# A hybrid decoder step: all attention gate units first, then its eight projections, with the parts of y beside them

**Trace summary.** One profiled execution on the slowest core, in us unless ns is written; L12 is line 12 of the kernel. 1 busy time (PEld: TensorE's weight loads), 2 busy tenths in 40 slices (PEclk: granted clock), 3 DMA queues, 4 the chain that ended last, 5 costly groups with the idle time before them and its releaser, 6 DMA issues.

```text
span 1141.0 us, 22371 instructions
## 1 busy us (share of the span) xinstructions
PE 1044.9 (92%) x8834; PEld 990.3 (87%) x8834; DVE 687.6 (60%) x1082; ACT 528.9 (46%) x1266; POOL 235.9 (21%) x293
## 2 busy tenths in 40 slices
PE   3999898898988999868999999999998999699998
PEld 2999788888888898758998998998998999599998
DVE  6867574656566491365676777776754567833432
ACT  5335465555645542014546556546444766621210
POOL 0312121323232000000221121211210789400000
PEclk9999999999999999567999999999999999799999
DMA  9543443445420373461345433552566989243221
GB/s 361 222 176 112 189 159 125 149 167 185 185 89 25 103 258 130 132 219 49 118 167 223 188 157 164 202 215 93 226 237 259 369 327 386 99 149 112 75 103 48
DMA packets 30313, 198.31 MB, mean 174 GB/s; under 512 B 4537, under 2 KB 6809, under 8 KB 20705
## 3 DMA queue, kind: packets, MB, share of 16 engines
q1 hardware_dynamic: 25712, 183.35, 42.6%
q0 software_dynamic: 4496, 13.54, 3.1%
HBM read 180.16 MB, written 104.70 MB: 250 GB/s over the span
## 4 chain that ended last, share of the span: by engine, by line
PE 63%; DVE 15%; ACT 11%; issue 6%; DMA 3%; SPq 0%; POOL 0%; DVEq 0%; ACTq 0%; POOLq 0%
PE bank L667 35%; PE bank L701 8%; PE bank L714 4%; ACT wH L1221 4%; DVE cacc L1624 2%; PE bank L889 2%; PE bank L843 2%; ACT Sx L1385 1%; DMA w_raw<-in_weights 1%; PE bank L981 1%; PE bank L963 1%; DVE yL L2029 1%; DMA slot<-in_state_ssm 1%; PE bank L955 1%; PE bank L790 1%
## 5 line engine op out<-in xcount | busy, mean ns | idle before, releaser
L667 PE MATMUL bank<-xH,wH 128*128 128x260 f32 x976 | 206.7, 293 | 9.7 <-DVEq L1547 7.6
L1603 DVE TENSOR_TENSOR wL<-w_raw,wH 128x2048 fp32r<-128x2048 f32 (+1 forms) x63 | 145.5, 2310 | 116.0 <-ACT wH L1221 114.7
L667 PE MATMUL bank<-xH,wL 128*128 128x260 f32 x976 | 198.1, 285 | 0.0
L667 PE MATMUL bank<-xL,wH 128*128 128x260 f32 x976 | 197.6, 284 | 0.0
L667 PEld LDWEIGHTS bank<-xH,wH 128*128 128x128 f32 x976 | 152.0, 191 | 17.5 <-issue 14.9
L1221 ACT CAST wH<-w_raw 128x2048 fp32r<-128x2048 f32 (+1 forms) x63 | 119.0, 1889 | 95.7 <-PE bank L667 82.4
L701 PE MATMUL bank<-wH,xH 128*128 128x256 f32 x480 | 144.4, 301 | 18.3 <-DVEq L1547 11.4
L667 PEld LDWEIGHTS bank<-xH,wL 128*128 128x128 f32 x976 | 152.0, 190 | 0.0
L667 PEld LDWEIGHTS bank<-xL,wH 128*128 128x128 f32 x976 | 151.9, 190 | 0.0
L701 PE MATMUL bank<-wL,xH 128*128 128x256 f32 x480 | 138.7, 289 | 0.0
L701 PE MATMUL bank<-wH,xL 128*128 128x256 f32 x480 | 138.4, 288 | 0.0
(11 more groups left out here) (290 smaller groups left out, 2113.8 us busy)
## 6 DMA issues: line engine op xcount, KB each, us to landing
w_raw<-in_weights SPq DMA_DIRECT2D x62, 1024.0 KB, 5.2
out_kvs<-in_cache SPq DMA_DIRECT2D x16, 2044.0 KB, 10.8
ring<-in_cache SPq DMA_DIRECT2D x48, 256.0 KB, 3.0
slot<-in_state_ssm SPq DMA_DIRECT2D x16, 512.0 KB, 6.4
out_ssm_s<-slot POOLq DMA_DIRECT2D x16, 512.0 KB, 6.8
out_kvs<-in_cache SPq DMA_DIRECT2D x8, 508.0 KB, 6.6
out_kvp<-st POOLq DMA_DIRECT2D x18, 128.0 KB, 3.7
out_kvp<-vv POOLq DMA_DIRECT2D x18, 128.0 KB, 5.2
```

The lines of the kernel that those rows point to most:

```text
L667: mm = pe.matmul(bk[hf].tile[:, 0:HALF], wslot(w, i)[:, k, s * P:(s + 1) * P], x[:, k, hf * HALF:(hf + 1) * HALF], start=(k == 0 and n == ...
L1603: TT(wL[:, i % 2, 0:k * n], raw[:, i % 2, 0:k * n], wH[:, i % 2, 0:k * n].bitcast(F32), ALU.subtract)\
```

**Old kernel.**

| | us |
|---|---|
| median of three runs | 1147.65 |
| lowest and highest | 1141.65, 1148.06 |
| profiled execution, own time | 1142.77 |
| profiled execution, span | 1141.0 |

**Computes.**

```python
    y = yg.reshape(b, t, D_SSD) * ssd_norm_w.astype(F32)      # gated, group-normalised scan output
    br_ssd = (y.astype(x.dtype) @ w_ssd_br).astype(F32)       # 2048 -> 1024
    ...
    o = o.reshape(b, t, D_ATT) * jax.nn.silu(z_att.astype(F32))
    br_att = (o.astype(x.dtype) @ w_att_br).astype(F32)       # 512 -> 1024
    mix = jax.nn.sigmoid(g_ssd.astype(F32)) * br_ssd + jax.nn.sigmoid(g_att.astype(F32)) * br_att
    out = x + mix.astype(x.dtype) @ w_out
```

**Patch.** The weight items and the beats are put in another order: ga 0 to 3, then ba 0 and ba 1, in place of ga 0, ga 1, ba 0, ga 2, ga 3, ba 1. The parts of y, which stood four to a beat in beats 14 to 17 (the last gate unit and the first three units of ba 1), stand two to a beat in beats 11 to 18 (the eight units of ba). `sfinal` stays with the last three units of ba 1, and `sread` of state u with beat u.

```diff
     items += [("gs", j) for j in range(4)]
-    for j in range(2):
-        items += [("ga", 2 * j), ("ga", 2 * j + 1), ("ba", j)]
+    items += [("ga", j) for j in range(4)] + [("ba", j) for j in range(2)]
     items += [("bs", j) for j in range(KD)]
...
     rest = [("gs", 2, 1), ("gs", 3, 0), ("gs", 3, 1)]
-    for j in range(2):
-        rest += [("ga", 2 * j + half, unit) for half in range(2) for unit in range(2)]
-        rest += [("ba", j, unit) for unit in range(4)]
+    rest += [("ga", j, unit) for j in range(4) for unit in range(2)]
+    rest += [("ba", j, unit) for j in range(2) for unit in range(4)]
     for beat, (kind, j, unit) in enumerate(rest):
...
         out.append(use)
-        left = len(rest) - 1 - beat
-        if left <= 4:
-            out += [("parts", u) for u in range(4 * (4 - left), 4 * (5 - left)) if u < UNITS]
+        at = beat - (len(rest) - KD)
+        if at >= 0:
+            out += [("parts", u) for u in range(2 * at, 2 * at + 2)]
```

**Outcome.** Slower: a run takes 0.58% more time than it did.

The median rises from 1147.04 us (1141.35 to 1153.61, 20 runs) to 1154.07 us (1149.98 to 1157.04, 20 runs). The ratio is 1.0058, with a 95% interval from 1.0039 to 1.0077: about 7 us slower. The profiled execution after has a span of 1152.9 us, 11.9 more than the one before. The two traces differ by more than the medians because the one before is a short execution: it took 1142.77 us, 4.3 less than its median, and the one after took 1154.77, 0.7 more than its median.

The account below looks back on a forecast made before the run. VectorE was taken to bound the kernel: cast 2, splits 4.6, state reads 12.9, parts 16.2, merges 8.0, small operations 2.9, together 46.6 us after about 953, put bs near 999.6; hence 1147.5 us, range 1139 to 1156.

Parts of the forecast that it names:

- VectorE bounds this stretch, not TensorE: Between the last gate unit and bs, VectorE's ordered work sets the time, while TensorE has some 18 us idle or slow.
- The last gate unit ends near 953: Gate matmuls before state group 3's spread: 528 in either order, so the last gate unit ends 16 us sooner.
- 46.6 us of VectorE's work to bs: VectorE's listed operations from the last gate unit's end to bs, putting bs near 999.6, half a microsecond later.
- the small operations of the sample rows: A term of VectorE's work before bs: nine small operations, 2.9 us.
- the sixteen parts, put at 1.01 us each: A term of VectorE's work before bs: sixteen parts of y at 1.01 us, 16.2 us in all.
- The two splits, put at 4.6: A term of VectorE's work before bs: two weight splits, 4.6 us together.
- The cast of the first weight item with its wait, put at 2: A term of VectorE's work before bs: about 2 us for the cast.
- The strongest slow way, to 1160 us: Thin stretch before bs: lower TensorE clock doubles each ba unit's 2.9 us, VectorE waits; 1160 us. Slower by over 1%: 0.16.
- Parts that meet less of GpSimd's work: Fast side, at y's parts: they could cost 0.6 instead of 1.01 us each and save about 6 us.
- the 1% held most likely: Whole kernel: a change in time within 1% was given a chance of 0.69.

**Why the prediction was wrong.**

The main cause of the 7 us: the scan projection bs waits for the sixteen parts, the VectorE subtractions that make y's low parts. The new order sets five pairs of them beside GpSimd's work on the sample states, and a VectorE subtraction with both inputs in SBUF stands still while GpSimd's operations read there: a part then lasts up to 2.92 us instead of 0.68. The sixteen parts took 15.2 us before and 22.4 after. The last two weight splits ahead of bs (the subtractions that make a weight item's low half) took 4.6 us before and 7.2 after.

Four other kernels show it. With the parts alone moved behind all state reads, the kernel took 1147.51 us, level with before (ratio 0.9996, 0.9966 to 1.0026). With GpSimd's two state operations cut to an eighth, the old order took 1142.21 and the new one 1141.42: with the collisions nearly gone (parts 10.3 and 11.8 us) the change is neutral. With fills in place of these operations in the new order, which write but read nothing, GpSimd was busy for 42.96 of 90 us against 42.17 with the operations, no part lasted over 0.694 us, and the kernel took 1140.01.

- *VectorE bounds this stretch, not TensorE.* Right. From 960 to 1000 us VectorE is busy 9.3 to 9.6 of every 10 us after the change, TensorE 4.0 to 8.4.
- *The last gate unit ends near 953, since 528 matmuls stand before it in both orders.* Right: 951.99.
- *From there 46.6 us of VectorE's work to bs, so bs at 999.6 and no change in time.* This is the step that failed; it measured 57.5 (951.99 to 1009.51). The list of operations was right (the small operations of the sample rows are ten, not nine, but take the 2.9 us that it gave them), and three durations were wrong. The largest is the sixteen parts, put at 1.01 us each, 16.2: they measured 22.4, 6.2 more. (Neighbouring parts overlap a little, so the group that the 1.01 came from had occupied 15.2 us, not 16.2.) The 1.01 was the mean of a group in which most parts lasted 0.68 and a few up to 2.87; it was carried over as if it were a property of the instruction. The spread was in the trace of before. Its row, and that of after (duration in ns: shortest, median, longest):

```profile
L2029 DVE TENSOR_TENSOR yL<-ygn,yH x16: 678/685/2867, 971.5 to 996.3; 128x512 fp32r<-128x512 f32 x16
L2027 DVE TENSOR_TENSOR yL<-ygn,yH x16: 677/692/2916, 961.8 to 1008.5; 128x512 fp32r<-128x512 f32 x16
```

  In the new order other parts meet GpSimd, and more of them. The two splits, put at 4.6, measured 2.7 and 4.5, 2.6 more, for the same reason: each began within a GpSimd multiplication or just ahead of one, and ended 2.2 us after its end. The cast of the first weight item with its wait, put at 2, measured 3.2 (951.99 to 955.23), as ScalarE first does the gate's own two operations. The remaining 0.9 was not resolved further.
- *The strongest slow way, to 1160 us: TensorE's lower clock, the units of the attention projection ba at half pace, VectorE waiting for them.* It did not come. The clock did fall, to a granted 0.66 from 980 to 1000 us, a mix of its two levels (1.2 and 2.4 GHz), but before the change it stood at 0.66 there too, and VectorE waited for no ba unit. (The eight ba units, 192 matmuls, are 23 us at full pace, not 24.) What the clock cost is seen at the start of bs, in the rows of the kernel after:

```profile
960.00:970.00 10.00, 5.98 (x52) 5.77 (x51) 9.30 (x11) 6.26 (x19) 7.88 (x6) 0.96 0.61 177
970.00:980.00 10.00, 8.43 (x48) 8.18 (x48) 9.64 (x9) 6.34 (x14) 7.97 (x4) 0.70 0.47 194
980.00:990.00 10.00, 5.75 (x26) 5.29 (x25) 9.64 (x9) 3.47 (x10) 7.73 (x6) 0.66 0.26 105
990.00:1000.00 10.00, 4.03 (x19) 4.06 (x20) 9.37 (x11) 4.76 (x11) 2.98 (x2) 0.66 0.32 117
1000.00:1010.00 10.00, 5.49 (x43) 5.05 (x43) 8.95 (x21) 4.69 (x8) 0.00 (x0) 1.00 0.32 108
1010.00:1020.00 10.00, 10.00 (x73) 10.00 (x73) 1.56 (x1) 0.00 (x0) 0.00 (x0) 0.83 0.63 253
1020.00:1030.00 10.00, 10.00 (x86) 10.00 (x85) 3.84 (x4) 2.43 (x2) 0.00 (x0) 1.00 0.18 58
```

  The columns are the stretch, its length, the busy time of TensorE's matmuls and weight loads, VectorE, ScalarE and GpSimd with counts, the granted clock, and the DMA's share and rate. From 1010 to 1020 us at 0.83 TensorE issued 73 matmuls, in the next 10 us at full clock 86; the 13 missing are worth 1.5 us at 0.12 us each. In the kernel before it issued 86 in the first full slice of bs, 1000 to 1010 us, at 1.00. So this is about the 1.4 us by which the way from bs to the end grew between the two profiles. In the kernel after, TensorE had stood idle from 1006 us to the start of bs; in the kernel before, it had been busy for 0.95 of the three us ahead of bs. Whether that made the difference was not tested. The clock is a small part of the loss. At a mean granted clock of 0.954 or 0.955 over the whole execution, nine runs of the kernel before (of the 31 timed later) took 1143.2 to 1145.8 us and five of the kernel after 1150.0 to 1150.9: at equal clock the gap is still 5.8 us between the means.
- *Parts that meet less of GpSimd's work could cost 0.6 and save about 6.* The mechanism was in the text, as the way to a faster result, and the price was about right: moved behind the state reads the parts took 9.9 us, 6.3 less than the 16.2 (0.68 each at the shortest, not 0.6). That the loss, 6.2, has the same size is chance. What wasn't asked is when GpSimd's additions come under the new order. They can be placed from the list of steps and a few durations: a state read frees ScalarE's scaling (2.4 us) and VectorE's reduction and merges (2.4 us), and then the addition and the parts begin within 0.2 us of each other. So it was in four of the five beats with state work and parts; in the first the parts came 1.3 us ahead of the addition and met the multiplication too.

The time lies inside the range that was given, and the change of 0.6% inside the 1% held most likely, but the forecast of no change did not hold: the ratio's interval excludes 1.

One thing is left unsettled in size. The two profiles differ by 11.9 us and the medians by 7.0; the sums above (6.2 and 2.6 of the excess) are of the profiled executions, and the share of each in the 7.0 was not measured by itself. Most of the gap goes with the clock: the profiled execution before ran at 0.955 and the one after at 0.950, and runs of the kernel before took 1143.9 us in the mean at 0.955 and 1148.1 at 0.951. The splits call for some care too. Over the whole kernel they took 145.5 us before and 146.1 after, because before the change one of 4.36 us stood at 945.84, ahead of the stretch compared here. VectorE then waited 2.57 us for a state's load, so it probably cost less there: the new order mainly moved that collision into the stretch that bs waits for.

**What to carry to other kernels.**

A mean duration in a profile belongs to the neighbours that the instruction had there. Where shortest and longest of one form are far apart (0.68 and 2.87 us here), find what ran beside the long ones and ask where they will lie after the change. When steps are interleaved in a regular beat, look for two engines that are released by the same event and come to conflicting operations after equal times: the collision then repeats in each beat. Moving the step away from the busy stretch, without taking out any work, gave 6.6 of the 7.0 us back.

**What the runs showed of the hardware.**

- A VectorE subtraction with two SBUF inputs that meets a GpSimd addition or multiplication and gives way ends only after it: a part about 0.5 us after its end, a weight split 2.2 us. The part then lasts up to 2.9 us instead of 0.69, the split 4.50 instead of 2.29. The profile counts this as busy and gives no releaser; only the spread of durations shows it. VectorE's operations with one input in PSUM (reads 0.67 us, merges 0.42) and its reduction (1.22 us) kept their length beside the same additions and multiplications. Beside GpSimd fills, which only write, the parts kept theirs too (0.694 at most).
- The block works both ways. In the kernel with the parts in the last three beats a weight split began at 973.10 and ended at 975.89, and a GpSimd addition that began at 973.81 took 4.30 us instead of 2.38, to 978.11. In the kernel after, a split that began at 987.58 took 4.50 us, although the GpSimd multiplication beside it began later, at 988.02, and took its usual 1.90. So the start times that the profile prints don't tell which of the two gives way. The Trainium skill says on the page "SBUF — State Buffer", in the section "Who interferes with whom", that the contention is an exclusive lock and that issue order decides who blocks. The traces agree with the lock: the blocked one ended 2.2 us after the other in both cases, nearly its whole length alone. On the order the first case agrees; in the second the printed starts are the other way round, and no run here shows when an operation was issued.
- Freeing the busy stretch of the parts moved the collision to other operations: four additions and multiplications of 128 columns, 0.29 us alone, took 1.4 to 2.5 us each.
